# Mixing groups summed in one half bank and emptied by a copy alone

## What was changed

The twelve mixing groups take the form `whole=True`, which the kernel before uses in the last group of four other stages. Each 512-column product of `wh` becomes two of 256 columns, both into the first half of the bank, and the product of `wl` is added there too. ScalarE then copies that half to `stage` and frees the bank; VectorE has no part in emptying. As these groups no longer count up `tmp_ready`, the later groups count 12 fewer before them (2 becomes 14, 3 becomes 15). The input products of the recurrence (`side<-uT,lbt`) are in fp32 before and after.

```diff
         for gi in range(12):
-            group(G_MIX + gi, Q_MIX + 2 * gi, 8, xs_of, lambda sl: None, ssm, 16 * gi)
+            group(G_MIX + gi, Q_MIX + 2 * gi, 8, xs_of, lambda sl: None, ssm, 16 * gi, whole=True)
...
+        def evac_whole(g, q_end, half, out):
+
+            for n in (2 * half, 2 * half + 1):
+                if n < SLAB_N - 1:
+                    act.wait_ge(bank_ready, 3 * g + n + 1)
+                else:
+                    act.wait_ge(slab_used, 4 * q_end)
+                A(out[:, n, :], G[n][:, 0:T], ACT.Copy).then_inc(bank_freed, 1)
...
         for gi in range(12):
-            walk(Q_MIX + 2 * gi, 8, split, ssm, 16 * gi, tail=lambda half: evac(G_MIX + gi, Q_MIX + 2 * gi + 2, half),
-                 tail_at=EVAC_ACT)
+            def out(half):
+                if half == 0:
+                    wait(act, loads["stash"], 16 * gi)
+                evac_whole(G_MIX + gi, Q_MIX + 2 * gi + 2, half, stage)
+            walk(Q_MIX + 2 * gi, 8, split, ssm, 16 * gi, tail=out, tail_at=EVAC_ACT)
...
         for gi in range(12):
-            def out(half):
-                if half == 0:
-                    wait(dve, loads["stash"], 16 * gi)
-                for n in (2 * half, 2 * half + 1):
-                    add(G_MIX + gi, n, stage[:, n, :], 2)
-            walk(Q_MIX + 2 * gi, 8, split, ssm, 16 * gi, POOL_NONE, tail=out, tail_at=EVAC_DVE)
+            walk(Q_MIX + 2 * gi, 8, split, ssm, 16 * gi, POOL_NONE)
...
-                    add(G_ATT + n, c, late_out(n)[:, c, :], 2)
+                    add(G_ATT + n, c, late_out(n)[:, c, :], 14)
```

More of the change, by code:

```diff
@@ L2348, in out @@
                 for c in (2 * half, 2 * half + 1):
-                    add(G_MRG + i, c, mt[:, c, :], 2)
+                    add(G_MRG + i, c, mt[:, c, :], 14)
             def hook(slot):
@@ L2374, in out @@
                     link(stt(norm_g[:, :], mod[:, 64:80], 1.0, V("mlp"), ALU.add, ALU.mult))
-                into_x(G_WO + i, Q_WO + 2 * i + 2, i, half, x, x, 2 if i < 3 else None, 32)
+                into_x(G_WO + i, Q_WO + 2 * i + 2, i, half, x, x, 14 if i < 3 else None, 32)
             def hook(slot):
@@ L2390, in out @@
                 for n in (2 * half, 2 * half + 1):
-                    add(g, n, fx[:, n, :], 3)
+                    add(g, n, fx[:, n, :], 15)
             walk(Q_FF + 16 * c + 2 * i, 8, split, hook, tail=out, tail_at=EVAC_DVE, ahead=ahead)
@@ L2404, in both @@
                 for n in (2 * half, 2 * half + 1):
-                    add(g, n, out(n), 3)
+                    add(g, n, out(n), 15)
             walk(Q_FF + 16 * c + 8 + 2 * i, 8, split, hook, tail=both, tail_at=EVAC_DVE)
@@ L2445, in out @@
                 dve.wait_ge(S("x_sum"), 4 * i + 4)
-                into_x(G_FF + 28 + i, Q_FF + 16 * (FF_QUARTERS - 1) + 10 + 2 * i, i, half, x, x, 3 if i < 3 else None, 80)
+                into_x(G_FF + 28 + i, Q_FF + 16 * (FF_QUARTERS - 1) + 10 + 2 * i, i, half, x, x, 15 if i < 3 else None, 80)
             def hook(slot):
```

## What the kernel has to compute

```python
def s5_branch(u, ...):
    ...
    bu_re = jnp.einsum('blgp,gnp->blgn', u32, bbar_re)
    bu_im = jnp.einsum('blgp,gnp->blgn', u32, bbar_im)
    ...
    _, _, s_re, s_im = lax.associative_scan(
        _ssm_combine, (a_seq_re, a_seq_im, bu_re, bu_im), axis=1)
...
        h = rms_norm(x, norm_mix_g[l]) * (1.0 + sc1) + sh1
        proj = h @ w_in[l]
        u, q, k, v, ga, gb = jnp.split(proj, split_at, axis=-1)
        y_ssm = s5_branch(u, ...)
```

## Baseline

| What | Value |
|---|---|
| Time, median of 3 runs | 2905.76 us |
| Profiled execution, time / span | 2905.02 / 2903.2 us |
| TensorE busy (share of span) | 2855.6 us (98%) |
| VectorE busy | 2155.2 us (74%) |
| ScalarE busy | 1488.7 us (51%) |
| Busy from 1668 to 1913 us: TensorE / VectorE / ScalarE | 244.75 / 221.61 / 196.41 of 245 us |
| Granted clock there | 1.00 |

### Profiler output for the unedited kernel

The page is one execution under the profiler, slowest core; times in us unless marked ns, Lnnn a source line. Parts: engine busy times, 40 slices in busy tenths (PEclk is TensorE's granted clock), DMA queues, the critical chain, the costliest instruction groups (busy, mean ns, idle before and its releaser), DMA issues.

```text
span 2903.2 us, 50760 instructions
## 1 busy us (share of the span) xinstructions
PE 2855.6 (98%) x17162; PEld 2499.4 (86%) x17162; DVE 2155.2 (74%) x3164; ACT 1488.7 (51%) x2140; POOL 451.3 (16%) x188
## 2 busy tenths in 40 slices
PE   7999999999999999999999999999999999999998
PEld 6888888888888888888897888888898888888887
DVE  6777777777689888888878888987786446565456
ACT  4454444444344444444445788766545444444443
POOL 0111101111000000000000000000004445455443
PEclk9999999999999999999999999999999999999999
DMA  6544444554568888788875555567785567667655
GB/s 234 170 152 148 158 157 158 165 168 169 163 215 306 303 305 318 285 314 302 309 276 198 172 168 180 174 206 238 267 299 180 190 209 246 232 229 247 203 183 179
DMA packets 199095, 637.03 MB, mean 219 GB/s; under 512 B 32312, under 2 KB 46776, under 8 KB 198208
## 3 DMA queue, kind: packets, MB, share of 16 engines
q1 hardware_dynamic: 165024, 601.92, 59.8%
q10 hardware_dynamic: 33952, 33.52, 3.6%
HBM read 619.61 MB, written 15.75 MB: 219 GB/s over the span
## 4 chain that ended last, share of the span: by engine, by line
PE 65%; issue 25%; DVE 5%; ACT 3%; DMA 1%; DVEq 0%; ACTq 0%; SPq 0%; POOL 0%; POOLq 0%
PE gemm L591 39%; PE gemm L595 20%; DVE wl L1635 2%; ACT wh L1057 1%; PE gemm L588 1%; PE gemm L589 1%; DVE dT L1833 1%; DVE dW L1831 1%; DMA raw<-in_stream 1%; DMA Em<-E_scratch 0%; DVE gB L1853 0%; ACT gA L1158 0%; DVE cb L1640 0%; ACT gB L1151 0%; PE side L726 0%
## 5 line engine op out<-in xcount | busy, mean ns | idle before, releaser
L591 PE MATMUL gemm<-xs,wh 128*128 128x512 f32 x5088 | 1609.8, 398 | 10.1 <-DVE cb L1640 3.4
L1057 ACT ACTIVATE wh<-raw 128x1024 fp32r<-128x1024 f32 x939 | 983.3, 1058 | 946.2 <-PE gemm L595 811.9
L1635 DVE TENSOR_TENSOR wl<-raw,wh 128x1024 fp32r<-128x1024 f32 x811 | 1033.6, 1280 | 417.6 <-ACT wh L1057 398.5
L595 PEld LDWEIGHTS gemm<-xs,wl 128*128 128x128 f32 x5088 | 956.3, 188 | 211.5
L595 PE MATMUL gemm<-xs,wl 128*128 128x256 f32 x5088 | 1006.4, 279 | 0.0
L591 PEld LDWEIGHTS gemm<-xs,wh 128*128 128x128 f32 x5088 | 774.0, 188 | 38.9 <-issue 22.5
L591 PE MATMUL gemm<-hid,wh 128*128 128x512 f32 x2112 | 665.0, 396 | 4.7 <-DVE xacc L1655 2.3
L595 PEld LDWEIGHTS gemm<-hid,wl 128*128 128x128 f32 x2368 | 436.8, 188 | 89.8
L595 PE MATMUL gemm<-hid,wl 128*128 128x256 f32 x2368 | 467.7, 279 | 0.0
L1563 POOL TENSOR_TENSOR wl<-raw,wh 128x1024 fp32r<-128x1024 f32 x128 | 346.9, 2716 | 363.6 <-ACT wh L1057 362.3
L591 PEld LDWEIGHTS gemm<-hid,wh 128*128 128x128 f32 x2112 | 318.6, 188 | 7.3 <-issue 2.7
(11 more groups left out here) (406 smaller groups left out, 1956.3 us busy)
## 6 DMA issues: line engine op xcount, KB each, us to landing
raw<-in_stream SPq DMA_DIRECT2D x940, 512.0 KB, 4.0
ada_a<-in_ada SPq DMA_DIRECT2D x144, 512.0 KB, 5.1
ada_b<-in_ada SPq DMA_DIRECT2D x48, 512.0 KB, 4.7
stash<-stage ACTq DMA_DIRECT2D x12, 512.0 KB, 3.0
att<-stash ACTq DMA_DIRECT2D x8, 384.0 KB, 5.7
x<-in_x SPq DMA_DIRECT2D x4, 512.0 KB, 5.6
A_scratch<-gB ACTq DMA_DIRECT2D x8, 256.0 KB, 3.5
Em<-E_scratch ACTq DMA_DIRECT2D x8, 256.0 KB, 5.9
```

Of the source, the lines that this page charges most:

```text
L591: mm(G[n][:, :], w, moving, start=first, stop=False, skip_group_check=True)
L595: op = mm(G[n][:, 0:T] if whole else G[n][:, T:2 * T], wl[:, slot, at:at + P], rhs(sl * SLAB_K + k)[:, 0:T], start=False, stop=last, skip_ ...
L1057: A(wh[:, slot, :], raw[:, slot, :], ACT.Copy).then_inc(hi_ready, 1)
L1635: tt(wl[:, slot, :], raw[:, slot, :], wh[:, slot, :].bitcast(F32), ALU.subtract).then_inc(lo_ready[slot], 1)
```

## Expected

The prediction took TensorE to bound the twelve mixing groups. 384 units at 0.011 us more each add 4.3 us to 2905.8, with nothing gained from VectorE: 2910 us, 0.15% slower, range 2905 to 2914 us.

## Timing with the edit

Run time stayed within half a per cent, up by 0.15%.

The changed kernel took 2911.40 us (median of 20 runs, 2908.33 to 2915.87), the kernel before 2906.44 us (20 runs, 2903.70 to 2912.73). The ratio is 1.0015, with a 95% interval of 1.0008 to 1.0022: slower by 0.15%, about 5 us of an interval of 2 to 6. The difference is small, but it is clear of the noise.

The account below looks back on a forecast made before the run.

Parts of the forecast that it names:

- TensorE bounds the mixing stage: Twelve mixing groups: TensorE sets the pace, idle only 0.4 us before its wide products over 327 us.
- the relief of VectorE: Mixing groups: 48 additions, 18.7 us of busy time, and 9.8 us of waiting leave VectorE, shortening nothing by itself.
- the strongest way to a faster kernel: Mixing weight loads: 17.8 us idle hides waits on VectorE's late weights or banks, all removed: 2892 us; over 0.2% faster, 0.08.
- TensorE waits for no bank: Mixing groups: TensorE is not seen waiting for a bank, so banks coming free an addition earlier gain nothing.
- The price of the split: Mixing groups: two k-chunks of one output chunk recur every 0.706 us instead of 0.695, 0.011 us more per unit.
- The total of 4.3 us: Twelve mixing groups: 384 units at 0.011 us more each make the kernel 4.3 us longer.

## Looking back

### Why the prediction held, and where it did not

The main cause is shown. The change turns 768 products of 512 columns into 1536 of 256, on the engine that sets the pace. With that split alone, and the emptying left as it was, the kernel took 2910.5 us against 2906.1 (ratio 1.0018, 1.0009 to 1.0027); the whole change took 2911.4 against 2906.4 (1.0015, 1.0008 to 1.0022). With the split made in 7200 such products, in all stages, the loss grew to 54 us. In the feed-forward part of that kernel, where TensorE was busy throughout, it was 12.6 us for some 1730 splits, 7.3 ns for each. Over the whole kernel the 54 us are not the price alone: 25.4 us fell in the second layer, on 1280 splits, where TensorE's idle time grew by 11.8 us and its granted clock fell to 0.50 three times.

Point by point:

- That TensorE bounds the mixing stage held. Its recurring unit of two wide and two narrow products went from 0.691 to 0.706 us, and the stage from 317.8 to 322.1 us, although VectorE had 48 additions less.
- That the relief of VectorE is worth almost nothing held. With the new emptying alone, which leaves out the products with the low parts, the kernel took 2905.0 us against 2906.1 (ratio 0.9994, 0.9985 to 1.0003). The idle time in front of the weight loads of the wide products, 17.8 us, on which the strongest way to a faster kernel rested, stood at 16.8 us after the change. These 16.8 us stand behind the recurrence's side products. The other 1.0 us did wait for banks, as that way supposed.
- That TensorE waits for no bank failed. The prediction read it from 0.4 us of idle time before the wide products, but at four of the twelve changes of group TensorE waited for a bank that VectorE freed late, 1.3 us in all. The change takes these waits away.
- The price of the split was mis-sized. The prediction took 0.695 us for the unit before, from four units in a row, of which the first was longer (0.71 us); over 316 units it is 0.691. So a unit costs 0.0153 us more and not 0.011, and the measured stretch of the stage 5.5 us and not 4.3.
- The total of 4.3 us came out as the stage measured it by luck, because the two misses cancel: 5.5 us for the splits less 1.1 us for the three waits inside that stretch are 4.4. The predicted 2910 us was 1.4 us below the measured time, half of it because the kernel before took 2906.4 us and not the 2905.8 that the sum started from.

The section "Wait — 56ns, not 53.3ns?" of the page "TensorE: Matmul & The Clock Gate" in the Trainium skill names a fixed cost of about 2.5 ns for each matmul beyond its columns; an estimate by that page is 768 x 2.5 = 1.9 us. The measured 7.3 to 7.6 ns for each added product with its weight load is three times that, and the measurement decides.

### What to carry to other kernels

On a kernel whose TensorE runs back to back, count the matmuls as well as the columns: cutting a product in two here cost 7.3 to 7.6 ns, whatever else it saved on engines that were not the bound. Do not take that price from a whole kernel: 54 us for 7200 splits gives 7.5 ns by luck, with 5.5 ns in the first layer and 19.8 ns in the second, where the split brought loads of instructions and idle time with it. Price such a change from the distances between starts over hundreds of like units, since four units were off by a quarter of the price. Idle time in a view by groups can hide short waits, as the modelled ends of matmuls cover them; a list of the units that last longer than the rest finds them, and so does the idle time before the weight loads.

### What the runs showed of the hardware

At a granted clock of 0.50 (1.2 GHz) the six narrow products of a unit took 1.28 us, in the run with all products split:

```profile
1145.04 0.63 PE L596 MATMUL gemm<-xs,wl 128*128 128x256 f32 x2
...
1146.32 0.63 PE L596 MATMUL gemm<-xs,wl 128*128 128x256 f32 x2
```

That is 0.2133 us for each, as long as 256 clocks of 1.2 GHz: one column a clock, and nothing over. In the mixing stage the granted clock was 1.00 (2.4 GHz) in both kernels. At it, a product of 256 columns recurs every 0.7064 / 6 = 0.1177 us, which is 11 ns more than 256 clocks (106.7 ns). If the narrow products cost the same in the kernel before, a product of 512 columns takes (0.6911 - 2 x 0.1177) / 2 = 0.2278 us there, 14.5 ns more than 512 clocks; this is an estimate. So the part over the columns grows far less than the columns do: two halves have 22 ns of it and one whole 14.5.

The second product of each pair uses the weights that are already there, and it loads them again: the trace of the kernel after has 766 loads of 188 ns for the second products as for the first. How the 7.3 to 7.6 ns of a split divide between that load and the matmul itself was not tried.

"Trainium Kernel Development and Optimization" of the Trainium skill, in its note on reading a trace, calls the busy time of matmuls a bad metric and the busy share of weight loads a good one. On the first the trace agrees: from 1668 to 1913 us TensorE was busy for 244.75 us before and 245.00 after, which tells nothing. On the second it does not in this case: the weight loads went from 199.98 to 224.04 us while the kernel did the same work in more time, since the split added loads and no work.
